# Row pitch of the activations, and four layouts of the weights' high part in a two-layer hybrid backbone

## The chip, the cores and the metric

One NeuronCore of a Trainium2 chip runs the whole program. The metric is the device time of one execution in microseconds (us); less is better. The engines that matter here are TensorE (PE, with its weight loads shown apart as PEld), VectorE (DVE) and ScalarE (ACT). SyncE (SP) and GpSimd (POOL) issue the DMAs.

## The reference

Two layers, run over 128 context tokens and 256 latent tokens (384 together) with a model width of 1024 and an FFN width of 2816. Everything is float32. Cut to what matters:

```python
def swiglu(h, wg, wu, wd):
    return (jax.nn.silu(h @ wg) * (h @ wu)) @ wd

def trunk_layer(x, m, ...):
    h = rmsnorm(x, g[0]) * (1 + m[:, :, 0, 1]) + m[:, :, 0, 0]
    x = x + 0.5 * m[:, :, 0, 2] * rmsnorm(swiglu(h, wg[0], wu[0], wd[0]), g[1])
    h = rmsnorm(x, g[2]) * (1 + m[:, :, 1, 1]) + m[:, :, 1, 0]
    p = h @ w_in
    ...                      # Fourier, Hyena and attention heads on the columns of p
    y = jnp.concatenate([y_f, y_h, y_a], axis=-1) @ w_out
    x = x + m[:, :, 1, 2] * rmsnorm(y, g[3])
    h = rmsnorm(x, g[4]) * (1 + m[:, :, 2, 1]) + m[:, :, 2, 0]
    x = x + 0.5 * m[:, :, 2, 2] * rmsnorm(swiglu(h, wg[1], wu[1], wd[1]), g[5])
```

So each layer has two FFNs, one before and one after the mixers; these are the four FFN stages that the change speaks of: (layer 0, n = 0), (layer 0, n = 1), (layer 1, n = 0), (layer 1, n = 1), in this order.

## The kernel before

All tokens lie along the free dimension, 384 of them, and features along the 128 partitions. `h_hi` and `h_lo` hold 8 rows (k = 0 to 7) of 386 values in each partition: 384 tokens and two columns for the shift vectors. `hid_hi` and `hid_lo` hold the FFN activations, 22 rows of 384.

A product of float32 accuracy is made of three matmuls in the float32r format, which keeps fewer bits: each operand is split into a high part and the low rest. The helper `three` (lines 539 to 541) issues high times high, then the same high weights with the low activations, then low weights with the high activations, all into one PSUM bank. Each of the three loads its own 128 x 128 weights.

The weights come in units. A gate or up unit has 8 chunks of 128 columns (1024), one for each k; a down unit has 11 (1408). SP's queue brings a unit into one of four `w_raw` buffers. ScalarE copies it into `w_hi`, which rounds it (`hi_part`, line 973), VectorE subtracts that from the raw values into `w_lo`, in the place of the raw ones (`lo_part`, line 1246), and then PE may use it. `units_done` frees the buffers: unit u + 4 is loaded when PE has done unit u. ScalarE's and VectorE's order is written out by hand: in gate/up, two high and two low parts per output tile stand between the steps that scale the gate, apply SiLU, multiply by up and split the result into `hid_hi` and `hid_lo`. An FFN stage has 44 gate and up units and 16 down units. The first four units of a stage are worked through k by k, as the rows of h become ready; from unit 4 on, PE takes one unit after another.

The input projection (16 units, 14 output tiles) and the output projection (8 units) use the same helper with h. Norms, modulation (the w_mod matmuls of line 548) and the mixers lie between.

Of the kernel before, what the change touches and what calls it, by code (L numbers as in the profile page):

```python
# [20 lines left out]
TB = T + 2  # L21
CTX, LAT = slice(0, NCTX), slice(NCTX, T)
# [34 lines left out]
ROWS_AT = 0  # L57
MIX_PIECES = 8
# [130 lines left out]
def build(nc, x_in, c_in, w_mod, vecs, b_mod, w_gu, w_dn, w_in, w_out, consts, feats, tneg, fhead, fpar,  # L189
# [4 lines left out]
    with ctx:  # L194
# [15 lines left out]
        h_hi, h_lo = sb("h_hi", [P, KT, TB], F32R), sb("h_lo", [P, KT, TB], F32R)  # L210
# [38 lines left out]
        prj = at("prj", [P, INT, PADT], F32, sc_at + 18432)  # L249
        mo[0] = sc_at + 18432 + INT * PADT * 4  # L250
# [25 lines left out]
        assert early[0] + 5 * NLAT * 4 + 2 * T * 4 <= sc_at + 18432  # L276
# [7 lines left out]
        fo = [sc_at + 18432]  # L284
# [106 lines left out]


# [140 lines left out]
        def _(pe):  # L533
            mm = nc.tensor.matmul

            def three(out, s, wn, k, rhs_hi, rhs_lo, first, last):

                c = slice(k * P, (k + 1) * P)
                mm(out, w_hi[:, wn, c], rhs_hi, start=first, stop=False)  # L539
                mm(out, w_hi[:, wn, c], rhs_lo, start=False, stop=False)  # L540
                return mm(out, w_lo[s][:, c], rhs_hi, start=False, stop=last)  # L541
# [107 lines left out]
            def first_units(layer, n, base, banks):  # L649

                def one(u, k):
                    last = three(bank[banks[u]][:, 0:TB], (base + u) % RAW, (base + u) % HIS, k, h_hi[:, k, :],
                                 h_lo[:, k, :], k == 0, k == KT - 1)
                    if k == KT - 1:
                        last.then_inc(units_done.sem, 1)
# [39 lines left out]
            def ffn(layer, n):  # L695
                first = ROUNDS - 1 - jobs_in(layer, n)

                def body(i, job):
                    for u in range(4):
# [6 lines left out]
                        for k in range(KT):  # L706
                            last = three(out, unit % RAW, unit % HIS, k, h_hi[:, k, :], h_lo[:, k, :], k == 0,
                                         k == KT - 1)
# [18 lines left out]
                for i in range(0, KT // 2):  # L727
                    for u in range(4):
# [15 lines left out]
            def project_in(layer):  # L744
                def tile_of(unit, tile, ks, first, last_):
# [144 lines left out]
            def project_out(layer):  # L890
                for i in range(0, OUTT // 4):
                    for u in range(4):
# [3 lines left out]
                        for k in range(KT):  # L896
# [3 lines left out]
                            last = three(bank[DOWN[u % 2]][:, 0:T], unit % RAW, unit % HIS, k, h_hi[:, k, 0:T],  # L900
# [13 lines left out]
        def _(act):  # L914
# [50 lines left out]
            def hi_part(layer, unit):  # L965
# [7 lines left out]
                A(w_hi[:, unit % HIS, 0:n], w_raw[unit % RAW][:, 0:n], ACT.Copy).then_inc(unit_hi.sem, 1)  # L973
# [46 lines left out]
            def ffn(layer, n):  # L1020
                def tile_steps(j):
# [12 lines left out]
                    A(hid_hi[:, j, :], hm[:, half, :], ACT.Copy).then_inc(hid_hi_done.sem, 1)  # L1034
# [134 lines left out]
        def _(dve):  # L1169
# [70 lines left out]
            def lo_part(layer, unit):  # L1240

                if layer * UNITS + unit >= DEPTH * UNITS:
# [3 lines left out]
                TT(w_lo[unit % RAW][:, 0:n], w_raw[unit % RAW][:, 0:n], w_hi[:, unit % HIS, 0:n],  # L1246
                   ALU.subtract).then_inc(unit_lo.sem, 1)
# [115 lines left out]
            def ffn(ch, layer, n):  # L1363
                first = ROUNDS - 1 - jobs_in(layer, n)

                def tile_steps(j):
# [35 lines left out]
                    TT(hid_lo[:, j, :], hm[:, half, :], hid_hi[:, j, :], ALU.subtract).then_inc(hid_lo_done.sem, 1)  # L1402
# [295 lines left out]
```

## Time and profile before

| what | value |
|---|---|
| median of the runs (2; 1646.35 to 1647.71 us) | 1647.03 us |
| span of the profiled execution | 1642.3 us |
| PE busy | 1575.9 us, 96% |
| PEld (weight loads) busy | 1458.5 us, 89% |
| VectorE busy | 868.3 us, 53% |
| ScalarE busy | 664.4 us, 40% |
| mean DMA rate | 158 GB/s |

The profile is one execution. A matmul's busy time overlaps its neighbours', as it is pipelined; the distance from one start to the next is the pace. A weight load overlaps the matmul before it. The chain that ended last is followed back from the last instruction. The granted clock is given in shares of 2.4 GHz. The low and high parts of the weights stand at lines 1246 and 973.

### The profile page before, as it was taken

The numbers are of one execution on the slowest core, as the hardware profiler recorded it, in microseconds if no ns is written. First come the engines' busy times: TensorE is split into PE (matmuls) and PEld (weight loads), VectorE is DVE, ScalarE is ACT, GpSimd is POOL, SyncE is SP. The second block draws the span as 40 slices with busy tenths as digits, with TensorE's granted clock in tenths as the row PEclk, the third lists the DMA queues.
The fourth block names the chain that finished last, engine by engine and source line by source line (L and its number), as shares of the span: only waits on it lengthen the run. The fifth ranks groups of instructions, "written<-read, shape, count | busy, mean of one in ns | idle before, by whom it ended". The sixth has DMA issues, their size and how long they took to land.

```text
span 1642.3 us, 23113 instructions
## 1 busy us (share of the span) xinstructions
PE 1575.9 (96%) x9394; PEld 1458.5 (89%) x9394; DVE 868.3 (53%) x1587; ACT 664.4 (40%) x1116; POOL 17.7 (1%) x39
## 2 busy tenths in 40 slices
PE   6999999999988999999999999999998899999997
PEld 2699989998866899989999998999896589999997
DVE  5365445326685665545346554533667656555433
ACT  2443334334445543434344333333452654443431
POOL 0000000001000000000000000000000000000000
PEclk8999999999999999999999999999999999999998
DMA  7744774346301533474353367534550053333431
GB/s 277 293 139 128 286 292 165 125 166 238 131 1 55 181 124 128 143 281 136 128 185 116 129 258 290 200 126 165 196 193 2 16 190 129 121 124 128 136 125 73
DMA packets 68730, 259.47 MB, mean 158 GB/s; under 512 B 9037, under 2 KB 10094, under 8 KB 68240
## 3 DMA queue, kind: packets, MB, share of 16 engines
q1 hardware_dynamic: 63344, 240.30, 41.7%
q0 software_dynamic: 3328, 15.60, 2.4%
q10 hardware_dynamic: 1952, 2.10, 0.5%
q8 instruction: 74, 1.21, 0.3%
q14 instruction: 32, 0.26, 0.1%
HBM read 251.42 MB, written 6.55 MB: 157 GB/s over the span
## 4 chain that ended last, share of the span: by engine, by line
PE 86%; DVE 9%; DMA 2%; ACT 2%; issue 1%; ACTq 0%; DVEq 0%
PE bank L539 25%; PE bank L541 25%; PE bank L540 25%; PE bank L548 3%; PE bank L886 1%; DVE x L1357 1%; DVE y L1355 1%; DVE h_lo L1296 1%; PE bank L848 1%; PE bank L599 1%; PE bank L771 1%; DMA w_raw<-w_gu 1%; DVE w_lo L1246 1%; PE bank L638 1%; DVE sb_s L1540 1%
## 5 line engine op out<-in xcount | busy, mean ns | idle before, releaser
L539 PE MATMUL bank<-h_hi,w_hi 128*128 128x386 f32 (+1 forms) x1760 | 604.2, 343 | 9.6 <-DVE h_lo L1296 6.8
L1246 DVE TENSOR_TENSOR w_lo<-w_raw,w_hi 128x1024 fp32r<-128x1024 f32 (+2 forms) x288 | 373.5, 1297 | 451.3 <-ACT w_hi L973 449.8
L541 PE MATMUL bank<-h_hi,w_lo 128*128 128x386 f32 (+1 forms) x1760 | 596.3, 339 | 0.0
L540 PE MATMUL bank<-h_lo,w_hi 128*128 128x386 f32 (+1 forms) x1760 | 595.8, 339 | 0.0
L973 ACT ACTIVATE w_hi<-w_raw 128x1024 fp32r<-128x1024 f32 (+2 forms) x288 | 321.2, 1116 | 430.6 <-DMA w_raw<-w_dn 190.0
L539 PEld LDWEIGHTS bank<-h_hi,w_hi 128*128 128x128 f32 x1760 | 332.0, 189 | 29.5 <-issue 14.4
L540 PEld LDWEIGHTS bank<-h_lo,w_hi 128*128 128x128 f32 x1760 | 332.8, 189 | 0.0
L541 PEld LDWEIGHTS bank<-h_hi,w_lo 128*128 128x128 f32 x1760 | 332.3, 189 | 0.0
L540 PE MATMUL bank<-hid_lo,w_hi 128*128 128x384 f32 x704 | 236.6, 336 | 0.0
L541 PE MATMUL bank<-hid_hi,w_lo 128*128 128x384 f32 x704 | 236.5, 336 | 0.0
L539 PE MATMUL bank<-hid_hi,w_hi 128*128 128x384 f32 x704 | 236.5, 336 | 0.0
L1027 ACT ACTIVATE sg<-sg,gate_b 128x128 f32<-128x128 f32 (+1 forms) x176 | 70.6, 448 | 164.8 <-DVE sg L1384 164.8
L539 PEld LDWEIGHTS bank<-hid_hi,w_hi 128*128 128x128 f32 x704 | 132.4, 188 | 0.0
L541 PEld LDWEIGHTS bank<-hid_hi,w_lo 128*128 128x128 f32 x704 | 132.3, 188 | 0.0
L540 PEld LDWEIGHTS bank<-hid_lo,w_hi 128*128 128x128 f32 x704 | 132.3, 188 | 0.0
L1389 DVE COPY up_b<-bank 128x2 f32<-128x2 f32 x88 | 13.9, 158 | 174.0 <-PE bank L541 174.0
L1034 ACT ACTIVATE hid_hi<-hm 128x384 fp32r<-128x384 f32 x88 | 46.3, 526 | 109.4 <-DVE hm L1396 109.4
L548 PE MATMUL bank<-w_m,csil 128*32 128x256 f32 x1152 | 79.5, 420 | 10.9 <-ACT csil L932 7.5
L548 PEld LDWEIGHTS bank<-w_m,csil 128*32 128x32 f32 x1152 | 36.0, 119 | 47.3 <-issue 15.7
L1396 DVE SCALAR_TENSOR_TENSOR hm<-hm,up_b,sg 128x128 f32<-128x128 f32 (+1 forms) x176 | 65.8, 415 | 6.0 <-ACT sg L1027 3.3
L1402 DVE TENSOR_TENSOR hid_lo<-hm,hid_hi 128x384 fp32r<-128x384 f32 x88 | 48.6, 552 | 2.4 <-ACT hid_hi L1034 2.4
L1384 DVE TENSOR_TENSOR sg<-bank,rstd 128x384 f32<-128x384 f32 x88 | 48.2, 548 | 0.0
(185 smaller groups left out, 989.9 us busy)
## 6 DMA issues: line engine op xcount, KB each, us to landing
w_raw<-w_gu SPq DMA_DIRECT2D x176, 512.0 KB, 3.5
w_m<-w_mod SPq DMA_DIRECT2D x144, 512.0 KB, 6.2
w_raw<-w_dn SPq DMA_DIRECT2D x64, 704.0 KB, 4.0
w_raw<-w_in SPq DMA_DIRECT2D x26, 512.0 KB, 3.7
w_raw<-w_out SPq DMA_DIRECT2D x16, 512.0 KB, 3.5
cst<-consts POOLq DMA_DIRECT2D x8, 688.0 KB, 8.8
spc<-spec POOLq DMA_DIRECT2D x8, 576.0 KB, 5.2
spec<-f_spec POOLq DMA_DIRECT2D x2, 1280.0 KB, 9.3
```

Of the source, the lines that this page charges most:

```text
L539: mm(out, w_hi[:, wn, c], rhs_hi, start=first, stop=False)
L540: mm(out, w_hi[:, wn, c], rhs_lo, start=False, stop=False)
L541: return mm(out, w_lo[s][:, c], rhs_hi, start=False, stop=last)
L548: last = mm(bank[to][32 * j:32 * j + 32, 0:256], csil[:, kt, :], w_m[:, kt % MSLOT, 256 * j:256 * j + 256], start=kt == 0, stop=kt == KT - 1)
L599: last = mm(bank[o % 5][:, :], f_cst[:, kt * 640 + j * P:kt * 640 + (j + 1) * P], src[:, 1 + kt, :], start=kt == 0, stop=kt == 1)
L973: A(w_hi[:, unit % HIS, 0:n], w_raw[unit % RAW][:, 0:n], ACT.Copy).then_inc(unit_hi.sem, 1)
L1027: last = A(sg[:, half, c], sg[:, half, c], ACT.Silu, bias=gate_b[:, half, s:s + 1])
L1034: A(hid_hi[:, j, :], hm[:, half, :], ACT.Copy).then_inc(hid_hi_done.sem, 1)
L1246: TT(w_lo[unit % RAW][:, 0:n], w_raw[unit % RAW][:, 0:n], w_hi[:, unit % HIS, 0:n], ALU.subtract).then_inc(unit_lo.sem, 1)
L1384: TT(sg[:, half, :], bank[GATE[half]][:, 0:T], rstd[:, :], ALU.mult).then_inc(gate_scaled.sem, 1)
L1396: last = STT(out=hm[:, half, c], in0=hm[:, half, c], scalar=up_b[:, half, s:s + 1], in1=sg[:, half, c], op0=ALU.add, op1=ALU.mult)
L1402: TT(hid_lo[:, j, :], hm[:, half, :], hid_hi[:, j, :], ALU.subtract).then_inc(hid_lo_done.sem, 1)
```

## The change

The rows of `h_hi`, `h_lo`, `hid_hi` and `hid_lo` lie 400 values (1600 bytes) apart in place of 386 (1544 bytes) and 384 (1536 bytes). To make room, a stretch of scratch is cut from 18432 to 17408 bytes.

In an FFN stage the chunks of a unit's high part are interleaved in groups of g: the first column of each chunk of the group, then the second of each, and so on, so that a chunk's 128 columns lie g values apart. g is 2 in layer 0, 1 in the first stage of layer 1 and 4 in its second. Of a down unit's 11 chunks those that fill no group make a smaller one (1 chunk for g = 2, 3 chunks for g = 4). ScalarE writes in that order, VectorE reads in it, and PE loads the weights with the step g. The low part stays as it was, and so do the projections. In the stages (layer 0, n = 1) and (layer 1, n = 0) all three matmuls also read their rows of activations from the last column to the first and write the bank in the same way, so that the result lies as before.

```diff
+ROW = 400
+MIX_FRONT = 17408
-        h_hi, h_lo = sb("h_hi", [P, KT, TB], F32R), sb("h_lo", [P, KT, TB], F32R)
+        h_hi, h_lo = sb("h_hi", [P, KT, ROW], F32R), sb("h_lo", [P, KT, ROW], F32R)
-        offset[0] = sc_at + 18432
+        offset[0] = sc_at + MIX_FRONT
-        hid_hi, hid_lo = sb("hid_hi", [P, FT, T], F32R), sb("hid_lo", [P, FT, T], F32R)
+        hid_hi, hid_lo = sb("hid_hi", [P, FT, ROW], F32R), sb("hid_lo", [P, FT, ROW], F32R)
...
+        FORMS = {(0, 0): (2, 1), (0, 1): (2, -1), (1, 0): (1, -1), (1, 1): (4, 1)}
+
+        def form(layer, unit):
+
+            for n in range(2):
+                if B_GU[n] <= unit < B_GU[n] + U_GU + U_DN:
+                    return FORMS[layer, n]
+            return (1, 1)
+
+        def runs(unit, g):
+
+            k = size(unit) // P
+            return [(0, k // g, g)] + ([(k // g * g, 1, k % g)] if k % g else [])
+
+        def chunk(layer, unit, k):
+
+            g, way = form(layer, unit)
+            for first, q, r in runs(unit, g):
+                if first <= k < first + q * r:
+                    at_ = (first + (k - first) // r * r) * P + (k - first) % r
+                    return slice(at_, at_ + (P - 1) * r + 1, r)
+
+        def high(layer, unit):
+
+            g, way = form(layer, unit)
+            out = []
+            for first, q, r in runs(unit, g):
+                c = slice(first * P, (first + q * r) * P)
+                hi = w_hi[:, unit % HIS, c].rearrange("p (q c r) -> p q r c", q=q, r=r)
+                raw = w_raw[unit % RAW][:, c].rearrange("p (q r c) -> p q r c", q=q, r=r)
+                lo = w_lo[unit % RAW][:, c].rearrange("p (q r c) -> p q r c", q=q, r=r)
+                out.append((raw, hi, lo))
+            return out
...
-            def three(out, s, wn, k, rhs_hi, rhs_lo, first, last):
-
-                c = slice(k * P, (k + 1) * P)
-                mm(out, w_hi[:, wn, c], rhs_hi, start=first, stop=False)
-                mm(out, w_hi[:, wn, c], rhs_lo, start=False, stop=False)
-                return mm(out, w_lo[s][:, c], rhs_hi, start=False, stop=last)
+            def three(out, layer, unit, k, rhs_hi, rhs_lo, first, last):
+
+                hi = w_hi[:, unit % HIS, chunk(layer, unit, k)]
+                if form(layer, unit)[1] < 0:
+                    out, rhs_hi, rhs_lo = out[:, ::-1], rhs_hi[:, ::-1], rhs_lo[:, ::-1]
+                mm(out, hi, rhs_hi, start=first, stop=False)
+                mm(out, hi, rhs_lo, start=False, stop=False)
+                return mm(out, w_lo[unit % RAW][:, k * P:(k + 1) * P], rhs_hi, start=False, stop=last)
...
-                A(w_hi[:, unit % HIS, 0:n], w_raw[unit % RAW][:, 0:n], ACT.Copy).then_inc(unit_hi.sem, 1)
+                for raw, hi, lo in high(layer, unit):
+                    last = A(hi, raw, ACT.Copy)
+                last.then_inc(unit_hi.sem, 1)
...
-                TT(w_lo[unit % RAW][:, 0:n], w_raw[unit % RAW][:, 0:n], w_hi[:, unit % HIS, 0:n],
-                   ALU.subtract).then_inc(unit_lo.sem, 1)
+                for raw, hi, lo in high(layer, unit):
+                    last = TT(lo, raw, hi, ALU.subtract)
+                last.then_inc(unit_lo.sem, 1)
```

On ScalarE, at the end of the first gate/up stage, where the first down units are prepared, stood before (w_raw_56 to w_raw_59 are the four raw buffers):

```order
L1027 ACTIVATE sg<-sg,gate_b 128x128
L1027 ACTIVATE sg<-sg,gate_b 128x256
L973 ACTIVATE w_hi<-w_raw_56 128x1408
L1034 ACTIVATE hid_hi<-hm 128x384
L973 ACTIVATE w_hi<-w_raw_57 128x1408
```

Now there stands:

```order
L1067 ACTIVATE sg<-sg,gate_b 128x128
L1067 ACTIVATE sg<-sg,gate_b 128x256
L1012 ACTIVATE w_hi<-w_raw_56 128x5x2x128
L1012 ACTIVATE w_hi<-w_raw_56 128x128
L1074 ACTIVATE hid_hi<-hm 128x384
L1012 ACTIVATE w_hi<-w_raw_57 128x5x2x128
L1012 ACTIVATE w_hi<-w_raw_57 128x128
```

Each down unit is two instructions, ten interleaved chunks and the eleventh; nothing has changed its place. On VectorE, at the same place of the program, stood before:

```order
L1396 SCALAR_TENSOR_TENSOR hm<-hm,up_b,sg 128x256
L1246 TENSOR_TENSOR w_lo_52<-w_raw_56,w_hi 128x1408
L1402 TENSOR_TENSOR hid_lo<-hm,hid_hi 128x384
L1246 TENSOR_TENSOR w_lo_53<-w_raw_57,w_hi 128x1408
L1383 COPY gate_b<-bank 128x2
```

Now there stands:

```order
L1437 SCALAR_TENSOR_TENSOR hm<-hm,up_b,sg 128x256
L1287 TENSOR_TENSOR w_lo_52<-w_raw_56,w_hi 128x1280
L1287 TENSOR_TENSOR w_lo_52<-w_raw_56,w_hi 128x128
L1443 TENSOR_TENSOR hid_lo<-hm,hid_hi 128x384
L1287 TENSOR_TENSOR w_lo_53<-w_raw_57,w_hi 128x1280
L1287 TENSOR_TENSOR w_lo_53<-w_raw_57,w_hi 128x128
L1424 COPY gate_b<-bank 128x2
```

The split is the same as on ScalarE. In the three stages with g over 1 there are 48 more instructions on each of the two engines. The order of PE's, SP's and POOL's instructions is as before.

## Rows read from the trace of the kernel before

**Rows 1.** Page: the span; busy time, share of the span and instructions by engine.

```profile
span 1642.3 us, 23113 instructions
PE 1575.9 (96%) x9394; PEld 1458.5 (89%) x9394; DVE 868.3 (53%) x1587; ACT 664.4 (40%) x1116; POOL 17.7 (1%) x39
```

**Rows 2.** Page, the chain that ended last: shares of the span by engine, then by line.

```profile
PE 86%; DVE 9%; DMA 2%; ACT 2%; issue 1%; ACTq 0%; DVEq 0%
PE bank L539 25%; PE bank L541 25%; PE bank L540 25%; PE bank L548 3%; PE bank L886 1%; DVE x L1357 1%; DVE y L1355 1%; DVE h_lo L1296 1%; PE bank L848 1%; PE bank L599 1%; PE bank L771 1%; DMA w_raw<-w_gu 1%; DVE w_lo L1246 1%; PE bank L638 1%; DVE sb_s L1540 1%
```

**Rows 3.** Timeline, PE, last gate/up stage (start us, us, engine, line, operation, operands).

```profile
1383.71 0.34 PE L539 MATMUL bank<-h_hi,w_hi 128*128 128x386 f32 x1
...
1515.56 0.34 PE L539 MATMUL bank<-h_hi,w_hi 128*128 128x386 f32 x1
```

**Rows 4.** Timeline, PE, last down stage: its first matmul and its last unit's first.

```profile
1537.04 0.33 PE L539 MATMUL bank<-hid_hi,w_hi 128*128 128x384 f32 x1
...
1622.84 0.34 PE L539 MATMUL bank<-hid_hi,w_hi 128*128 128x384 f32 x1
```

**Rows 5.** Timeline, PE, output projection of layer 0: 21 steps in its last unit.

```profile
544.23 0.34 PE L540 MATMUL bank<-h_lo,w_hi 128*128 128x384 f32 x1
...
547.92 0.34 PE L540 MATMUL bank<-h_lo,w_hi 128*128 128x384 f32 x1
```

**Rows 6.** Timeline, weight loads and matmuls as the last gate/up stage begins.

```profile
1344.24 0.19 PEld L539 LDWEIGHTS bank<-h_hi,w_hi 128*128 128x128 f32 x1 [1.66 <-DVE h_lo L1296]
1344.35 0.19 PEld L540 LDWEIGHTS bank<-h_lo,w_hi 128*128 128x128 f32 x1
1344.24 0.44 PE L539 MATMUL bank<-h_hi,w_hi 128*128 128x386 f32 x1 [1.18 <-DVE h_lo L1296]
1344.52 0.34 PE L540 MATMUL bank<-h_lo,w_hi 128*128 128x386 f32 x1
```

**Rows 7.** Timeline, weight loads of fp32 passes that stream 512 columns (attention).

```profile
508.34 2.79 PE L886 MATMUL bank<-prob_t,vtok 128*64 128x512 f32 x6 [1.67 <-ACT prob_t L1116]
509.25 0.14 PEld L886 LDWEIGHTS bank<-prob_t,vtok 128*64 128x64 f32 x1 [0.29 <-issue]
509.68 0.14 PEld L886 LDWEIGHTS bank<-prob_t,vtok 128*64 128x64 f32 x1 [0.29 <-issue]
```

**Rows 8.** Stretches of the FFN stages: busy us (x instructions) by engine, granted clock, DMA.

```profile
core 0: us, PE busy (x) PEld busy (x) DVE busy (x) ACT busy (x) POOL busy (x), PEclk, DMA share, GB/s
275.77:367.30 91.53, 91.53 (x532) 91.53 (x530) 31.87 (x33) 32.05 (x41) 0.00 (x0) 1.00 0.42 143
...
1344.24:1537.20 192.96, 191.61 (x1103) 189.63 (x1104) 116.39 (x220) 83.49 (x129) 0.00 (x0) 1.00 0.38 130
1537.20:1628.72 91.52, 91.52 (x531) 91.52 (x530) 28.34 (x28) 29.00 (x38) 0.00 (x0) 1.00 0.31 103
```

**Rows 9.** Lines by form: low and high parts of 1024 and 1408 columns (busy us, mean ns).

```profile
L1246 DVE TENSOR_TENSOR w_lo<-w_raw,w_hi 128x1024 fp32r<-128x1024 f32 x218 | 266.5, 1223 | 249.9 <-ACT w_hi L973 248.9
L1246 DVE TENSOR_TENSOR w_lo<-w_raw,w_hi 128x1408 fp32r<-128x1408 f32 x64 | 104.0, 1625 | 199.6 <-ACT w_hi L973 199.6
L973 ACT ACTIVATE w_hi<-w_raw 128x1024 fp32r<-128x1024 f32 x218 | 229.9, 1055 | 237.3 <-DMA w_raw<-w_gu 187.0 <-DMA w_raw<-w_in 27.8 <-DMA w_raw<-w_out 21.6
L973 ACT ACTIVATE w_hi<-w_raw 128x1408 fp32r<-128x1408 f32 x64 | 88.4, 1382 | 192.2 <-DMA w_raw<-w_dn 190.0 <-DVEq L1275 2.2
```

**Rows 10.** Timeline, last gate/up stage: low parts of units 4 and 5, their first matmuls.

```profile
1365.26 1.22 DVE L1246 TENSOR_TENSOR w_lo<-w_raw,w_hi 128x1024 fp32r<-128x1024 f32 x1
1368.67 1.22 DVE L1246 TENSOR_TENSOR w_lo<-w_raw,w_hi 128x1024 fp32r<-128x1024 f32 x1 [0.39 <-ACT w_hi L973]
1366.62 0.41 PE L539 MATMUL bank<-h_hi,w_hi 128*128 128x386 f32 x1
1370.95 0.34 PE L539 MATMUL bank<-h_hi,w_hi 128*128 128x386 f32 x1
```

More of the change, by code:

```diff
@@ L282, in build @@
         stat = at("stat", [P, 3, 4, QPK], F32, ss_at + 4096)
-        fo = [sc_at + 18432]
+        fo = [sc_at + MIX_FRONT]
         def fx(name, shape):
@@ L651, in one @@
                 def one(u, k):
-                    last = three(bank[banks[u]][:, 0:TB], (base + u) % RAW, (base + u) % HIS, k, h_hi[:, k, :],
-                                 h_lo[:, k, :], k == 0, k == KT - 1)
+                    last = three(bank[banks[u]][:, 0:TB], layer, base + u, k, h_hi[:, k, 0:TB],
+                                 h_lo[:, k, 0:TB], k == 0, k == KT - 1)
                     if k == KT - 1:
@@ L706, in body @@
                         for k in range(KT):
-                            last = three(out, unit % RAW, unit % HIS, k, h_hi[:, k, :], h_lo[:, k, :], k == 0,
+                            last = three(out, layer, unit, k, h_hi[:, k, 0:TB], h_lo[:, k, 0:TB], k == 0,
                                          k == KT - 1)
@@ L738, in ffn @@
                             f = part * (FT // 2) + k
-                            last = three(bank[DOWN[half]][:, 0:T], unit % RAW, unit % HIS, k, hid_hi[:, f, :],
-                                         hid_lo[:, f, :], f == 0, f == FT - 1)
+                            last = three(bank[DOWN[half]][:, 0:T], layer, unit + 4 * i, k, hid_hi[:, f, 0:T],
+                                         hid_lo[:, f, 0:T], f == 0, f == FT - 1)
                         last.then_inc(units_done.sem, 1)
@@ L749, in tile_of @@
                     for n_, k in enumerate(ks):
-                        last = three(bank[tile % 4][:, 0:TB], unit % RAW, unit % HIS, n_, h_hi[:, k, :], h_lo[:, k, :],
+                        last = three(bank[tile % 4][:, 0:TB], layer, unit, n_, h_hi[:, k, 0:TB], h_lo[:, k, 0:TB],
                                      first and n_ == 0, last_ and n_ == len(ks) - 1)
@@ L899, in project_out @@
                                 pe.wait_ge(cat_lo.sem, cat_lo.at(layer, 8))
-                            last = three(bank[DOWN[u % 2]][:, 0:T], unit % RAW, unit % HIS, k, h_hi[:, k, 0:T],
+                            last = three(bank[DOWN[u % 2]][:, 0:T], layer, unit + 4 * i, k, h_hi[:, k, 0:T],
                                          h_lo[:, k, 0:T], k == 0, k == KT - 1)
@@ L1033, in tile_steps @@
                         act.wait_ge(f_stored.sem, f_stored.at(DEPTH - 1, 48))
-                    A(hid_hi[:, j, :], hm[:, half, :], ACT.Copy).then_inc(hid_hi_done.sem, 1)
+                    A(hid_hi[:, j, 0:T], hm[:, half, :], ACT.Copy).then_inc(hid_hi_done.sem, 1)
                 for j in range(FT):
@@ L1401, in tile_steps @@
                     dve.wait_ge(hid_hi_done.sem, hid_hi_done.at(layer, tile + 1))
-                    TT(hid_lo[:, j, :], hm[:, half, :], hid_hi[:, j, :], ALU.subtract).then_inc(hid_lo_done.sem, 1)
+                    TT(hid_lo[:, j, 0:T], hm[:, half, :], hid_hi[:, j, 0:T], ALU.subtract).then_inc(hid_lo_done.sem, 1)
                 for j in range(FT):
```

8 lines of the change are left out of this document (4 added, 4 removed).

## The prediction

> **What bounds the kernel now.** I read the page's busy shares first. PE is busy 1575.9 of 1642.3 us; VectorE and ScalarE are busy about half of the span and less [rows 1]. The chain that ended last is PE for 86%, 75% of it in three lines, L539 to L541, the helper three() [rows 2]. So the time is the number of three()'s matmuls times the distance from one start to the next. Their recorded 0.34 us is no pace, since neighbours overlap. The code gives their number: an FFN stage has 44 gate and up units of 24 and 16 down units of 33, so 1056 + 528. Four stages, two input projections (336 each) and two output projections (192 each) make 7392.
>
> Next, the timeline for the pace. In the last gate/up stage 744 matmuls lie between the two rows of [rows 3]: (1515.56 - 1383.71) / 744 = 0.1772 us each, streaming 386 columns out of h. In the last down stage 495 lie between the rows of [rows 4]: (1622.84 - 1537.04) / 495 = 0.1733 us, with 384 columns out of the FFN activations. In the output projection 384 columns are read out of h: 21 steps between the rows of [rows 5], (547.92 - 544.23) / 21 = 0.1757 us. At the full clock of 2.4 GHz, which was granted in the FFN stages [rows 8], 384 columns are 0.160 us and 386 are 0.1608 us. So there are 13.3 ns on top of the columns for the activations, whose rows are 1536 bytes apart, and 15.7 to 16.4 ns for h, whose rows are 1544 bytes apart. With equal columns the row address alone changes the pace by 2.4 ns. A stream at one column per cycle feels where its row lies.
>
> Third, the weight load, which overlaps the matmul before it. After an idle stretch it can be seen bare: the first load starts at 1344.24, the second at 1344.35, when the first weights are in; from then on each load starts as the matmul before it starts [rows 6]. So a load takes 0.106 to 0.11 us (0.28 from the first matmul to the second, less the even pace of 0.174; or from load to load). I use 0.108; it has 0.065 us to spare under a matmul of 0.173 us. It would have to grow by 60% before PE saw it.
>
> **The change part by part.** The order of matmuls, DMAs and waits is unchanged; PE, SP and POOL issue what they issued. Four things can move time.
>
> *Rows 1600 bytes apart.* All rows of h now start at a multiple of 64 bytes, as those of the activations did already. I take the pace of the activations plus two columns, 0.1733 + 0.0008 = 0.1742 us. Then 4224 + 672 matmuls of 386 columns gain 3.0 ns each, 14.9 us, and the 384 of the output projections 2.4 ns each, 0.9 us: **-15.8 us**. If the length of 386 columns, and not the address, makes the uneven pace, the gain is about 0. If rows must lie 512 bytes apart or a multiple of that, as the old 1536 do and 1600 don't, the 2112 down matmuls lose what the output projection shows, 2.4 ns each: +5.1 us. Bounds -15.8 and +5.1; I take the first, for the activations' pace is the nearest row and an even one.
>
> *The high weights in another order.* Each load of a high chunk reads 128 values that lie 8 bytes apart in layer 0 (both stages), 16 bytes apart in the last stage, and 12 for its last three down chunks. Each chunk is loaded twice per k, before the first and the second of the three matmuls. No load in the trace has a step. From below: nothing, the 0.065 us cover it. From above I take the half pace that the trace does have: a pass of a full fp32 matmul streams 512 columns in 0.43 us [rows 7], 0.84 ns a column against 0.45 in three(), so a reader that is fed half as well takes twice as long. A load twice as long is 0.216 us, no longer hidden, and costs 0.216 - 0.174 = 41.4 ns before a gate/up matmul and 42.3 before a down one. For 16 bytes I take this upper end: four times the stretch of memory for the same 128 values, in an engine whose pace already moves by 2.4 ns with the address alone. That is 44 x 8 x 2 = 704 loads in gate/up, 29.1 us, and 16 x 8 x 2 = 256 in down, 10.8 us: **+39.9 us**, all of it in the last stage. For 8 and 12 bytes I take 0, since a load up to 60% longer stays hidden; the upper end is 2112 x 42 ns = 88 us.
>
> On this the Trainium skill (Advanced Engine Details and Errata, SBUF Cachelines) says that memory is read in lines of 16 bytes and that two hits on a line are needed to hide the access. By it a step of 8 bytes costs nothing and one of 16 does; it gives no size, and no run here shows it yet.
>
> *Rows and bank read backwards.* In the second stage of layer 0 and the first of layer 1, 2 x 1584 matmuls stream their rows from the end and write the bank from its end. No row shows it. From below 0; from above the half pace, 0.322 us instead of 0.1733, +0.149 x 3168 = +471 us. I take **0**: neighbouring values are still read one after another, so each access serves as many as before.
>
> *ScalarE and VectorE.* ScalarE writes the high part with the step, VectorE reads it, and the 48 down units of three stages are split into two instructions on each. By [rows 9] ScalarE needs (1382 - 1055) / 384 = 0.85 ns and VectorE (1625 - 1223) / 384 = 1.05 ns a value, on top of 0.18 and 0.15 us. The split costs 48 x 0.18 and 48 x 0.15 us, in down stages where both engines are busy a third of the time [rows 8]: 0. If the 16-byte step halves both engines, a gate/up unit takes 0.87 us more on ScalarE and 1.07 on VectorE. Over 44 units of the last stage VectorE would go from 116.4 to 163 us of 193: still not the bound. It shows at the stage's start alone, where unit 4's low part ends at 1366.48 and PE begins it at 1366.62, and unit 5's ends at 1369.89 for 1370.95 [rows 10]: there the later weights come through, **+1 us** once, 2 us in each of three stages at most.
>
> Sum against the profiled execution: 1642.3 - 15.8 + 39.9 + 0 + 1 = 1667.4 us. The median shown, 1647.03, lies 4.8 us above that span, for what lies around it: **1672 us**, 1.5% slower, less than the about 2% that a measurement of this kernel can tell from no change.
>
> **The rivals.**
> A. *All loads stay hidden.* For it: 0.065 us of cover and an engine that may take its 128 values at one per access anyway. Then the rows alone act: 1647 - 15.8 = 1631 us. It decides from the point where a 16-byte load takes no more than 0.173 us.
> B. *Loads take turns from the stream.* The 13.3 ns beyond the columns would be what a packed load takes; spread r times as wide it takes r times. The uneven pace of h speaks for a stream that is disturbed, the evenness of the down stages for a fixed amount. 2048 loads of step 2 cost 13.3 ns (27.3 us), 960 of step 4 cost 40 (38.4), 96 of step 3 cost 26.7 (2.6): 68.3 - 15.8 on 1647 is 1700 us. Against it stands the Trainium skill (SBUF — State Buffer, Who interferes with whom): moving operand and weights are read through two ports of their own. By that rule B would cost nothing.
> C. *Reading backwards runs at half pace.* 1672 + 471 = 2143 us. For it: a stream at one column per cycle has nothing to spare. The Trainium skill (Advanced Engine Details and Errata, PSUM Cachelines) says that any pattern in PSUM that is not contiguous slows matmuls much. A backward row might count as such; it keeps pairs together, which the page asks for, so I give it little.
> D. *Backward rows pay a small price*, as h did for its odd start: 3 ns x 3168 = 9.5 us, 1682 us.
> E. *The overhead falls*: if wider loads disturbed the stream less, 13.3 ns on 7392 matmuls are there to be won, 98 us; a third of it gives 1614 us.
>
> **How the numbers follow.** Chances: my forecast 0.33, A 0.29, B 0.15, C 0.12, D 0.06, E 0.05. The likeliest gives 1672, with its own range of 1660 to 1693 (pitch gain from all to less than none). The range takes in A, B and D as well and leaves out C and E: 1626 to 1702. Slower than 1680 us: B, C, half of D and a third of the forecast (no pitch gain), 0.41. Faster than 1614: E, 0.05. Within 2%: the rest, 0.54.
>
> **What would show it.** By the timeline of the changed kernel: starts 0.174 us apart in gate/up of layer 0 and in the input projections (else the pitch did not act); 0.173 in all down stages but the last; backward stages equal to forward ones (else C or D); in the last stage two steps of 0.216 and one of 0.174 in every three (0.174 throughout is A). B shows as 0.187 in layer 0's first stage. VectorE or ScalarE as the releaser of PE within a stage would make the whole account wrong.

## The result, and the profile after

The changed kernel takes 1710.36 us (median of 2 runs, 1709.24 to 1711.47) against 1647.03: 1.040 times as long, 95% interval 1.038 to 1.042. It is slower, and above the forecast's upper end of 1702. (One of the ten executions of e2_pitch, a kernel further down, took 4448.8 us where the others took 1641.79 to 1649.76; its ratio leaves that one out.)

The page of the changed kernel (the lines that answer to [rows 1, 2]; the three lines of `three` are now L577 to L579, and the last three rows are the page's groups of its weight loads in gate/up and the projections):

```profile
span 1707.5 us, 23209 instructions
PE 1637.0 (96%) x9394; PEld 1520.9 (89%) x9394; DVE 921.3 (54%) x1635; ACT 737.9 (43%) x1164; POOL 17.8 (1%) x39
...
PE 86%; DVE 8%; ACT 2%; DMA 2%; issue 1%; ACTq 0%; DVEq 0%
...
L577 PEld LDWEIGHTS bank<-h_hi,w_hi 128*128 128x128 f32 x1760 | 379.5, 216 | 32.7 <-issue 15.5
L578 PEld LDWEIGHTS bank<-h_lo,w_hi 128*128 128x128 f32 x1760 | 386.5, 220 | 0.0
L579 PEld LDWEIGHTS bank<-h_hi,w_lo 128*128 128x128 f32 x1760 | 338.9, 193 | 0.0
```

The span grew by 65.2 us and PE's busy time by 61.1. VectorE grew by 53.0 and ScalarE by 73.5, but neither took a larger share of the chain than before. So the end is still set by PE, and the question is in which stage its pace changed. Stretches of the changed kernel, as in [rows 8]: the first down stage, the last gate/up stage, the last down stage:

```profile
core 0: us, PE busy (x) PEld busy (x) DVE busy (x) ACT busy (x) POOL busy (x), PEclk, DMA share, GB/s
276.19:368.78 92.59, 92.59 (x531) 92.59 (x530) 33.06 (x47) 34.64 (x56) 0.00 (x0) 1.00 0.42 142
1353.47:1585.97 232.50, 231.24 (x1103) 229.00 (x1104) 150.90 (x222) 123.50 (x130) 0.00 (x0) 1.00 0.32 108
1585.97:1693.87 107.90, 107.90 (x532) 107.90 (x530) 42.23 (x42) 45.77 (x53) 0.00 (x0) 1.00 0.26 88
```

Against [rows 8] the last gate/up stage went from 192.96 to 232.50 us and the last down stage from 91.52 to 107.90: 55.9 us of the 65.2 lie in the stage with the 16-byte step. The first down stage (8-byte step) went from 91.53 to 92.59. The granted clock is 1.00 in these stretches, before and after, so none of it is the clock.

The timeline of weight loads in the last gate/up stage of the changed kernel shows how it is lost (start us, us, engine, line, operation):

```profile
1400.54 0.31 PEld L577 LDWEIGHTS bank<-h_hi,w_hi 128*128 128x128 f32 x1
1400.75 0.33 PEld L578 LDWEIGHTS bank<-h_lo,w_hi 128*128 128x128 f32 x1
1400.98 0.21 PEld L579 LDWEIGHTS bank<-h_hi,w_lo 128*128 128x128 f32 x1
1401.18 0.31 PEld L577 LDWEIGHTS bank<-h_hi,w_hi 128*128 128x128 f32 x1
```

From one load's start to the next it is 0.21, 0.23 and 0.20 us (over the stage the medians are 213, 233 and 195 ns, 641 in all), where three matmuls took 3 x 0.1772 = 0.532 us [rows 3]. The low part's load, L579, is packed as before, yet its interval is 18 ns longer too.

ScalarE and VectorE in that stretch, by form (busy us, mean ns of one, idle time before and its releasers), and then what PEld waited for (total us, times, longest):

```profile
L1012 ACT ACTIVATE w_hi<-w_raw 128x1024 fp32r<-128x1024 f32 x43 | 88.0, 2047 | 27.0 <-DMA w_raw<-w_gu 24.3 <-DMA w_raw<-w_dn 2.6
L1287 DVE TENSOR_TENSOR w_lo<-w_raw,w_hi 128x1024 fp32r<-128x1024 f32 x43 | 86.6, 2015 | 34.9 <-ACT w_hi L1012 34.8
```

```profile
PEld bank L577 <- DVE h_lo L1337: 2.2, 2, 1.7
PEld bank L577 <- issue: 1.7, 2, 1.2
PEld bank L577 <- DVE w_lo L1287: 0.3, 1, 0.3
```

Both engines take nearly twice as long a unit as in [rows 9] (1055 and 1223 ns), and the weight loads wait for a low part once, for 0.3 us (the wait for `h_lo` comes as the stage begins and was there before, [rows 6]). So PE's pace here is not VectorE's or ScalarE's doing.

The paces of all stages follow, in ns from one matmul of `three` to the next. They are worked out from the starts in the trace: the median over a stage's whole units, without each unit's first step (and without a gate/up stage's first four units).

| kernel | stage 1 gu / dn | stage 2 gu / dn | stage 3 gu / dn | stage 4 gu / dn | projections in / out |
|---|---|---|---|---|---|
| before | 177.2 / 173.4 | 177.2 / 173.3 | 177.2 / 173.4 | 177.2 / 173.3 | 177.2 / 174.9 |
| changed | 177.4 / 175.4 | 178.4 / 175.1 | 178.7 / 175.5 | 214.7 / 204.3 | 177.2 / 176.4 |
| pitch alone (e2_pitch) | 177.2 / 173.6 | 177.2 / 173.6 | 177.2 / 173.6 | 177.2 / 173.6 | 177.2 / 176.4 |

(gu is gate/up, dn is down; stages 1 to 4 are the FFN stages in the order of the program. The output projection's units differ a little; the one of [rows 5] showed 175.7.)

### The profile page after: what moved, and what is told of

Its sections match the earlier page's. It is cut to its first block, busy times and chain, and to the rows that moved or that the text cites. A ratio compares the mean times of both kernels' runs of the same rounds, so it can differ in the third digit from the quotient of the medians.

```text
span 1707.5 us, 23209 instructions
## 1 busy us (share of the span) xinstructions
PE 1637.0 (96%) x9394; PEld 1520.9 (89%) x9394; DVE 921.3 (54%) x1635; ACT 737.9 (43%) x1164; POOL 17.8 (1%) x39
## 4 chain that ended last, share of the span: by engine, by line
PE 86%; DVE 8%; ACT 2%; DMA 2%; issue 1%; ACTq 0%; DVEq 0%
PE bank L577 26%; PE bank L578 25%; PE bank L579 24%; PE bank L586 3%; PE bank L924 1%; DVE x L1398 1%; DVE y L1396 1%; PE bank L886 1%; PE bank L637 1%; PE bank L809 1%; DVE h_lo L1337 1%; DVE w_lo L1287 1%; DMA w_raw<-w_gu 1%; DVE sb_s L1581 1%; DMA f_neg<-tneg 1%
## 5 line engine op out<-in xcount | busy, mean ns | idle before, releaser
L1287 DVE TENSOR_TENSOR w_lo<-w_raw,w_hi 128x1024 fp32r<-128x1024 f32 (+3 forms) x336 | 426.4, 1282 | 467.2 <-ACT w_hi L1012 466.4
L577 PE MATMUL bank<-h_hi,w_hi 128*128 128x386 f32 (+1 forms) x1760 | 625.6, 355 | 12.3 <-DVE h_lo L1337 7.3
L578 PE MATMUL bank<-h_lo,w_hi 128*128 128x386 f32 (+1 forms) x1760 | 619.3, 352 | 0.0
L579 PE MATMUL bank<-h_hi,w_lo 128*128 128x386 f32 (+1 forms) x1760 | 600.5, 341 | 0.0
L1012 ACT ACTIVATE w_hi<-w_raw 128x1024 fp32r<-128x1024 f32 (+3 forms) x336 | 398.9, 1208 | 414.6 <-DMA w_raw<-w_dn 184.6
L577 PEld LDWEIGHTS bank<-h_hi,w_hi 128*128 128x128 f32 x1760 | 379.5, 216 | 32.7 <-issue 15.5
L578 PEld LDWEIGHTS bank<-h_lo,w_hi 128*128 128x128 f32 x1760 | 386.5, 220 | 0.0
L579 PEld LDWEIGHTS bank<-h_hi,w_lo 128*128 128x128 f32 x1760 | 338.9, 193 | 0.0
L577 PE MATMUL bank<-hid_hi,w_hi 128*128 128x384 f32 x704 | 246.3, 350 | 0.0
L578 PE MATMUL bank<-hid_lo,w_hi 128*128 128x384 f32 x704 | 245.6, 349 | 0.0
L579 PE MATMUL bank<-hid_hi,w_lo 128*128 128x384 f32 x704 | 238.0, 338 | 0.0
L578 PEld LDWEIGHTS bank<-hid_lo,w_hi 128*128 128x128 f32 x704 | 156.2, 222 | 0.0
L577 PEld LDWEIGHTS bank<-hid_hi,w_hi 128*128 128x128 f32 x704 | 153.4, 218 | 0.0
L579 PEld LDWEIGHTS bank<-hid_hi,w_lo 128*128 128x128 f32 x704 | 134.9, 192 | 0.0
```

The lines of the kernel that those rows point to most:

```text
L577: mm(out, hi, rhs_hi, start=first, stop=False)
L578: mm(out, hi, rhs_lo, start=False, stop=False)
L579: return mm(out, w_lo[unit % RAW][:, k * P:(k + 1) * P], rhs_hi, start=False, stop=last)
L1012: last = A(hi, raw, ACT.Copy)
L1287: last = TT(lo, raw, hi, ALU.subtract)
```

## The experiments

Medians stand beside those of the kernel before on the same chip.

**Which part carries the loss.** Three kernels take the change apart. e1_undo16 is the changed kernel with its last stage packed again:

```diff
-        FORMS = {(0, 0): (2, 1), (0, 1): (2, -1), (1, 0): (1, -1), (1, 1): (4, 1)}
+        FORMS = {(0, 0): (2, 1), (0, 1): (2, -1), (1, 0): (1, -1), (1, 1): (1, 1)}
```

> The changed kernel with the last stage's high part packed again (step 4 becomes 1); everything else as changed. Theory L (a load of 128 values 16 bytes apart takes twice as long as a packed one and is no longer hidden): the last gate/up stage falls from 232.5 to about 193 us and the last down stage from 108.1 to about 92.7, together 55 us; the time is 1655 us, 0.5% over before. Rival T (every load takes turns from the stream in proportion to its spread): the same here, but the stages with a step of 8 bytes would then still pay 13 ns a load, 28 us in layer 0, which the trace of the changed kernel does not show (177.5 ns in its first gate/up stage). Rival V (VectorE and ScalarE, slower at that step, hold PE back): also the same time, but then waits for them should have stood in PE's last stage.

Measured: 1654.44 us against 1644.43, ratio 1.0051 (1.0035 to 1.0068). The last stage's stretches are those of the kernel before again:

```profile
1354.51:1547.39 192.88, 191.48 (x1107) 189.52 (x1104) 116.34 (x220) 83.49 (x129) 0.00 (x0) 1.00 0.40 131
1547.39:1639.06 91.67, 91.67 (x531) 91.67 (x530) 28.37 (x28) 29.08 (x38) 0.00 (x0) 1.00 0.31 103
```

e10_step16 does the reverse: the old rows, nothing backwards, only the 16-byte step in the last stage.

```diff
-        FORMS = {(0, 0): (2, 1), (0, 1): (2, -1), (1, 0): (1, -1), (1, 1): (4, 1)}
+        FORMS = {(0, 0): (1, 1), (0, 1): (1, 1), (1, 0): (1, 1), (1, 1): (4, 1)}
-        h_hi, h_lo = sb("h_hi", [P, KT, ROW], F32R), sb("h_lo", [P, KT, ROW], F32R)
+        h_hi, h_lo = sb("h_hi", [P, KT, TB], F32R), sb("h_lo", [P, KT, TB], F32R)
-        hid_hi, hid_lo = sb("hid_hi", [P, FT, ROW], F32R), sb("hid_lo", [P, FT, ROW], F32R)
+        hid_hi, hid_lo = sb("hid_hi", [P, FT, T], F32R), sb("hid_lo", [P, FT, T], F32R)
```

> The kernel before with the 16-byte step of the last stage alone: row pitches of before, all else packed and forwards. Theory L, with the late start behind a load that was waited for: last gate/up stage about 231 us for 193, last down stage about 108 for 91.5, together +55 us, 3.3% over before. If part of the last stage's loss came from the row pitch or from what ran before it, the loss here is smaller than the 55.9 us of the changed kernel's last stage.

Measured: 1704.0 us against 1644.63, ratio 1.0359 (1.034 to 1.0378). The last stage alone is slow:

```profile
1348.79:1581.74 232.95, 231.97 (x1107) 229.83 (x1104) 150.65 (x222) 123.44 (x129) 0.00 (x0) 1.00 0.33 108
1581.74:1690.22 108.48, 108.48 (x531) 108.48 (x530) 42.45 (x42) 45.99 (x53) 0.00 (x0) 1.00 0.26 87
```

Against [rows 8] that is 40.0 + 17.0 = 57.0 us, and the median moved by 59.4. So the 16-byte step costs its 56 to 57 us at either pitch, and the rest of the change some 10 us (e1_undo16).

e2_pitch keeps the 1600-byte rows alone (all four entries of FORMS are (1, 1)).

> The kernel before with the row pitch of 1600 bytes alone: all high parts packed, nothing read backwards. Theory P (rows go at the even pace only when they lie a multiple of 512 bytes apart): gate/up 177.4 ns as before, down 175.4 instead of 173.3 ns, so 2112 x 2.1 = 4.4 us, 1652 us. Rival G, that of the prediction (a multiple of 64 bytes is enough and the gain was eaten by steps and backward reading): gate/up 174.2 ns, down 173.3, 1631 us.

Measured: 1645.39 against 1644.43 us, ratio 1.0009 (0.9997 to 1.0021). Its first down and last gate/up stretch:

```profile
276.67:368.35 91.68, 91.68 (x532) 91.68 (x530) 31.95 (x33) 32.16 (x41) 0.00 (x0) 1.00 0.41 143
1344.63:1537.55 192.92, 191.50 (x1103) 189.54 (x1104) 116.38 (x220) 83.48 (x129) 0.00 (x0) 1.00 0.39 130
```

The pitch alone gains nothing (gate/up 177.2 ns as before) and loses nearly nothing (down 173.6 instead of 173.3, output projection 176.4 instead of 174.9). Both theories of the expectation fall. The span is 0.5 us longer than that of the kernel before: neither of the forecast's bounds for this term, -15.8 and +5.1 us, but nearly the "about 0" that it named for the case that the length of 386 columns makes the uneven pace. The 175.4 ns of the changed kernel's first down stage is therefore the 8-byte step's: its stretch is 92.59 in the changed kernel and 91.68 here.

**What a spread load costs, and why more than its length.** The open question was why 960 loads of 0.213 us cost 56 us and not 40. One theory had the load set the pace in itself (L in the expectations), another that the load takes turns with the stream (T), so that the cost would follow the streamed columns. e3_steps, at the old pitch and all forwards, tries steps of 12, 32 and 16 bytes, and in the last stage shorter streams:

```diff
+        FORMS = {(0, 0): (3, 1), (0, 1): (8, 1), (1, 0): (4, 1), (1, 1): (4, 1)}
...
+                if layer == 1 and unit >= B_GU[1]:
+                    cut = slice(0, 192 if unit < B_DN[1] else 256)
+                    out, rhs_hi, rhs_lo = out[:, cut], rhs_hi[:, cut], rhs_lo[:, cut]
```

> Row pitches of before, nothing backwards. High part with step 3 (12 bytes) in the first stage, 8 (32 bytes) in the second, 4 (16 bytes) in the third and fourth; in the fourth stage all matmuls stream only 192 columns in gate/up and 256 in down, so that half of the gate and up sums and a third of the down sums are left out of the output. Theory L: step 3 near 178 ns (a load grows by less than 60%), step 4 at the 227 to 234 ns that the changed kernel showed, with the load and not the stream setting the pace: with 192 columns the matmuls ahead of which a spread load stands stay at 213 ns or more. If what counts is that each value lies in a piece of its own, step 8 costs the same as step 4; if it is the distance, a load of step 8 takes about 0.43 us. Rival T: 13.3 ns for each further packed load's worth, so step 3 gives 200 ns, step 8 about 267, and with 192 columns the pace falls with the columns to about 80 + 67 = 147 ns.

Measured: 1830.73 us (one run; 1644.43 before). Loads of the last down stage, with 256 columns, from the timeline:

```profile
1760.21 0.31 PEld L580 LDWEIGHTS bank<-hid_hi,w_hi 128*128 128x128 f32 x1
1760.42 0.33 PEld L581 LDWEIGHTS bank<-hid_lo,w_hi 128*128 128x128 f32 x1
1760.65 0.21 PEld L582 LDWEIGHTS bank<-hid_hi,w_lo 128*128 128x128 f32 x1
1760.79 0.31 PEld L580 LDWEIGHTS bank<-hid_hi,w_hi 128*128 128x128 f32 x1
```

With a third of the columns gone the two spread intervals are the same 0.21 and 0.23 us (medians 212 and 233), and only the third, which waits for a stream and not for a load, shrank, from 194 ns in the changed kernel's last down stage to 141: 53 ns, which is 128 columns at 2.4 GHz. So the price of a spread load does not depend on how many columns are streamed beside it, and taking turns is refuted. The Trainium skill (SBUF — State Buffer, Who interferes with whom) gives weights and moving rows ports of their own; these rows agree.

The sizes of the steps, from the recorded length of the first gate/up stage's loads, where they stay hidden: changed kernel (8 bytes), then this one (6 of 8 chunks at 12 bytes, 2 at 8):

```profile
L577 PEld LDWEIGHTS bank<-h_hi,w_hi 128*128 128x128 f32 x287 | 56.3, 196 | 3.3 <-issue 3.3
L579 PEld LDWEIGHTS bank<-h_hi,w_lo 128*128 128x128 f32 x287 | 54.2, 189 | 0.0
```

```profile
L580 PEld LDWEIGHTS bank<-h_hi,w_hi 128*128 128x128 f32 x285 | 67.9, 238 | 3.3 <-issue 3.3
L582 PEld LDWEIGHTS bank<-h_hi,w_lo 128*128 128x128 f32 x284 | 53.8, 189 | 0.0
```

A packed load is recorded as 189 ns, one with an 8-byte step as 196, and one with a 12-byte step as (238 x 8 - 196 x 2) / 6 = 252. On a bare packed load of 108 ns [rows 6] that makes about 115 and 171 ns (an estimate: record less the packed record's 81 ns of overlap; the 16-byte loads are on record with 309 ns and stand 213 apart, 96 less, by which the 12-byte load would take 156): both under a matmul. From 16 bytes on the load sets the pace: the interval of the first of two spread loads is 213 ns, 220 for 32 bytes (in the second stage) and, in the next kernel, 210 for 24. So the load grows with the step up to 16 bytes and hardly beyond. The Trainium skill (Advanced Engine Details and Errata, SBUF Cachelines) says that memory is read in lines of 16 bytes and needs two hits on a line; the measured order agrees with it: 8 bytes next to nothing, 12 between, 16 and more the full price.

e5_lospread gives the low part's load the step as well: in the last stage all three loads are spread, in the third the low one alone; in the first gate/up stage packed loads have 192 columns only.

```diff
+        FORMS = {(0, 0): (1, 1), (0, 1): (6, 1), (1, 0): (1, 1), (1, 1): (4, 1)}
...
+                    wide = k - k % 4
+                    if (wide + 4) * P <= size(unit):
+                        lo_at = slice(wide * P + k % 4, wide * P + k % 4 + (P - 1) * 4 + 1, 4)
```

> Row pitches of before, nothing backwards. Spread loads cost 41 ns more per three matmuls in the changed kernel than 2 x 213 + 174 ns; this asks where that stands. First gate/up stage: packed, but only 192 columns are streamed (half of these sums are left out). Second stage: high part with step 6 (24 bytes). Third stage: high part packed, the low weights' load reads with step 4 (it takes values of other columns, so the products are wrong numbers of the right size). Fourth stage: high with step 4 and low read with step 4 too. Theory B (a stream that had to wait for its load starts some 20 ns late, and the load behind it with it): fourth stage 233 ns for all three, third stage 174 + 213 + 194 = 581 per three, 194 ns on average. Rival S (each change between a packed and a spread load costs 20 ns): fourth stage 213 ns for all three, third 601 per three. Step 6 the same as 4 and 8, about 216 ns on average in gate/up. First stage: the packed load sets the pace, 108 ns by S, 128 by B.

Measured: 1758.41 us (one run; 1644.82 before). Loads of the last gate/up stage, then of the third, then of the first with 192 columns:

```profile
1450.02 0.33 PEld L581 LDWEIGHTS bank<-h_lo,w_hi 128*128 128x128 f32 x1
1450.26 0.33 PEld L587 LDWEIGHTS bank<-h_hi,w_lo 128*128 128x128 f32 x1
1450.49 0.33 PEld L580 LDWEIGHTS bank<-h_hi,w_hi 128*128 128x128 f32 x1
```

```profile
950.30 0.31 PEld L587 LDWEIGHTS bank<-h_hi,w_lo 128*128 128x128 f32 x1
950.51 0.21 PEld L580 LDWEIGHTS bank<-h_hi,w_hi 128*128 128x128 f32 x1
950.71 0.19 PEld L581 LDWEIGHTS bank<-h_lo,w_hi 128*128 128x128 f32 x1
950.88 0.31 PEld L587 LDWEIGHTS bank<-h_hi,w_lo 128*128 128x128 f32 x1
```

```profile
130.09 0.19 PEld L581 LDWEIGHTS bank<-h_lo,w_hi 128*128 128x128 f32 x1
130.20 0.19 PEld L587 LDWEIGHTS bank<-h_hi,w_lo 128*128 128x128 f32 x1
130.31 0.19 PEld L580 LDWEIGHTS bank<-h_hi,w_hi 128*128 128x128 f32 x1
```

Where all loads are spread each interval is 234 ns, not the 213 of the first one; where one in three is spread the medians are 213, 196 and 177. So the interval *behind* a spread load is some 20 ns longer than it would be: behind another spread load 233 for 213, behind a stream 196 for 177. In the last stage of the changed kernel that is 20 + 18 = 38 ns for every three matmuls. Rival S, 213 ns for all three, fell. Theory B fell in part, in that the delay would come with any load that PE waits for: packed loads under 192 columns go 112 ns apart, only 4 more than a bare load.

The starts of the matmuls put the same loss into one number for each spread load. Here are four of e10_step16's last gate/up stage:

```profile
1450.51 0.40 PE L577 MATMUL bank<-h_hi,w_hi 128*128 128x386 f32 x1
1450.75 0.39 PE L578 MATMUL bank<-h_lo,w_hi 128*128 128x386 f32 x1
1450.98 0.34 PE L579 MATMUL bank<-h_hi,w_lo 128*128 128x386 f32 x1
1451.15 0.40 PE L577 MATMUL bank<-h_hi,w_hi 128*128 128x386 f32 x1
```

Two of three steps are long (medians over the stage 235, 234 and 177 ns). In e5_lospread, where one in three is spread, one step is long (177, 178 and 232), and where all are, all are (234, 234 and 235). So a matmul with 16-byte weights takes 234 ns and one with packed weights its usual pace. 704 loads at 234 - 177 ns and 256 at 234 - 173 are 40.1 + 15.6 = 55.7 us, about what the last stage lost. Whether the load itself takes 213 ns and some 20 are lost behind it, or it takes 234, these runs do not tell; why is open as well.

**Backwards.** e4_back, at the old pitch and packed, reads the rows backwards alone in stage 1, writes the bank backwards alone in stage 2, does both in stage 3 and neither in stage 4 (1, 2, 3 and -1 are marks in FORMS).

```diff
+                if way == 2:
+                    rhs_hi, rhs_lo = rhs_hi[:, ::-1], rhs_lo[:, ::-1]
+                if way == 3:
+                    out = out[:, ::-1]
```

> Row pitches of before, all high parts packed. First stage: rows of the activations read backwards, bank written forwards; second stage: bank written backwards only (both mirror the tokens, so these stages compute something else); third stage: both; fourth stage: neither. The changed kernel showed gate/up at 178.3 and 178.8 ns where both are backwards against 177.5 where neither is, and 175.1 to 175.5 against 175.4 in down. Theory R (a row read from its last column starts in the middle of a 16-byte piece): the first and third stage cost 1 to 1.5 ns in gate/up, the second none. Rival W (the bank): the second and third cost it, the first none. If backwards ran at half pace anywhere, a stage would stand at 320 ns.

Measured: 1650.54 us (one run; 1644.43 before). Its four down stages, each from its first matmul:

```profile
278.67:372.12 93.45, 93.45 (x532) 93.45 (x531) 32.03 (x33) 32.13 (x42) 0.00 (x0) 1.00 0.41 140
760.35:852.03 91.68, 91.68 (x532) 91.68 (x531) 32.03 (x33) 32.13 (x42) 0.00 (x0) 1.00 0.41 143
1070.33:1163.77 93.44, 93.44 (x532) 93.44 (x531) 32.08 (x33) 32.32 (x42) 0.00 (x0) 1.00 0.41 141
1543.21:1634.89 91.68, 91.68 (x532) 91.68 (x531) 28.35 (x28) 29.20 (x39) 0.00 (x0) 1.00 0.31 103
```

Reading backwards costs 1.8 us a down stage (3.3 ns a matmul; 1.7 in gate/up), writing the bank backwards nothing: 91.68 in both. The Trainium skill (Advanced Engine Details and Errata, PSUM Cachelines) says that any pattern in PSUM that isn't contiguous slows matmuls much; a backward one does not, here.

So rival W fell. Theory R has the right place, but its reason is not shown: it forecast 1 to 1.5 ns in gate/up, and the down stages, whose rows of 384 values end on a whole 16-byte piece, pay twice what gate/up does.

**Address or length.** e6_row2048 puts the rows of h 2048 bytes apart (h_lo is h_hi, to have the room) and streams 384 of the 386 columns in the gate/up of stages 2 and 4; e7_row1544 is its control at the old 1544.

```diff
-        h_hi, h_lo = sb("h_hi", [P, KT, ROW], F32R), sb("h_lo", [P, KT, ROW], F32R)
+        h_hi = sb("h_hi", [P, KT, 512], F32R)
+        h_lo = h_hi
...
+                if B_GU[1] <= unit < B_DN[1]:
+                    out, rhs_hi, rhs_lo = out[:, 0:T], rhs_hi[:, 0:T], rhs_lo[:, 0:T]
```

> All packed and forwards; the activations of the FFN 1536 bytes apart as before; h's rows 2048 bytes apart. To make room the low part of h lies over its high part, so both streams read the low part and the output is wrong. In the second and fourth gate/up stage only 384 columns are streamed, which leaves out the two shift columns. Theory P (rows a multiple of 512 bytes apart go at an even pace, 13.3 ns over their columns): 174.2 ns with 386 columns, 173.3 with 384. Rival N (the 386 columns are what makes h slow): 177 ns with 386 and 173.3 to 175 with 384.

> The control for rows 2048 bytes apart: the same, low part of h over its high part, with the 1544 bytes of before. Theory P: 177 ns with 386 columns and 175.4 (as in the output projection of before) with 384. Rival N: 177 ns with 386, 173.3 with 384. If laying the low part over the high part matters by itself, it shows here.

Measured: 1639.84 and 1640.73 us (one run each; 1644.82 before; the shorter stages leave work out). Matmuls of e6_row2048, 8 steps with 386 columns and 15 with 384:

```profile
961.54 0.34 PE L581 MATMUL bank<-h_hi,w_hi 128*128 128x386 f32 x1
...
962.96 0.34 PE L580 MATMUL bank<-h_hi,w_hi 128*128 128x386 f32 x1
```

```profile
1420.07 0.33 PE L580 MATMUL bank<-h_hi,w_hi 128*128 128x384 f32 x1
...
1422.67 0.33 PE L580 MATMUL bank<-h_hi,w_hi 128*128 128x384 f32 x1
```

(962.96 - 961.54) / 8 = 0.1775 us and (1422.67 - 1420.07) / 15 = 0.1733 us. Over the stages: 386 columns 176.7 at 2048 bytes and 177.0 at 1544; 384 columns 173.3 at 2048 and 175.9 to 176.2 at 1544. Both theories were half right: 386 columns are slow at every pitch tried, and 384 columns of h go evenly at 2048 but not at 1544.

If 386 columns pay for their odd length, wider streams might go evenly. e8_wide2048 streams 388, 392, 400 and 416 columns in the four gate/up stages at 2048 bytes, e9_wide1600 384, 388, 392 and 400 at 1600 bytes with a low part of its own (the added columns are zeros).

```diff
+        NS = {(0, 0): 388, (0, 2): 392, (1, 0): 400, (1, 2): 416, (0, 1): TB, (1, 1): TB}
...
-                        out = bank[(UP if up else GATE)[half]][:, 0:TB]
+                        w_ = NS[layer, 2 * n]
+                        out = bank[(UP if up else GATE)[half]][:, 0:w_]
```

> As with rows of h 2048 bytes apart before (low part over high part, so the numbers are wrong), but gate/up streams 388, 392, 400 and 416 columns in the four stages, the ones behind 386 being zeros. 384 columns gave 173.4 to 174 ns and 386 gave 177.2 there. Theory F (a count that fills whole 16-byte pieces, a multiple of 4, goes at the even pace of 13.3 ns over its columns): 175.0, 176.7, 180.0 and 186.7 ns, so 388 columns would be faster than 386. Rival H (only a multiple of 64 bytes or more does): 388 and 392 stay at 178 ns or more and 400 and 416 are even at best.

> Rows of h 1600 bytes apart with a low part of its own, the activations of the FFN 1536 apart, all packed and forwards. Gate/up streams 384 columns in the first stage (leaves out the two shift columns, so that stage's sums lack the shift), then 388, 392 and 400, the ones behind 386 being zeros. Theory F without need of a multiple of 512 bytes: 173.6 as the down stage had with rows 1600 bytes apart, then 175, 176.7 and 180 ns. Theory P beside it: 176 ns with 384 as in the output projection, and 388 to 400 uneven and 2 to 3 ns above these.

Measured: 1659.1 and 1651.52 us (one run each; 1648.51 before). By stage:

| columns | 384 | 386 | 388 | 392 | 400 | 416 |
|---|---|---|---|---|---|---|
| ns, rows 2048 bytes apart | 173.3 | 176.7 | 176.7 | 177.4 | 180.0 | 188.2 |
| ns, rows 1600 bytes apart | 176.4 | 177.2 | 177.1 | 177.5 | 182.4 | |

Two columns more than 384 cost 3.4 ns at 2048 bytes, though they are worth 0.8; the next two cost nothing. So theory F fell (175.0 and 176.7 ns were expected for 388 and 392), and of rival H the bound of 178 ns fell. At 2048 bytes 400 columns are even again (400 / 2.4 GHz + 13.3 ns = 180.0), 416 are not (188.2 for 186.7). The fastest stream with all 386 columns of h is 176.7 ns, against 177.2 in the kernel before; 0.5 ns on 4896 matmuls would be 2.4 us (an estimate). No version here that computes the whole program beats that kernel.

## Why the prediction was wrong, point by point

The forecast was +25.1 us on the profiled span, and +65.2 were measured. Two steps of the forecast failed above all: it credited the rows' pitch with a gain that is not there (16.3 us of the difference), and it set the price of a 16-byte load too low (14.9 us). The difference, 40.1 us, has three named parts; the stretches are from each stage's first matmul to its last.

| term | forecast | measured | by |
|---|---|---|---|
| row pitch | -15.8 | +0.5 | spans of e2_pitch (1642.8) and before |
| 16-byte loads, last stage, with the wait at its start | +40.9 | +55.8 | changed against e2_pitch: 39.6 in gate/up, 16.2 in down |
| 8-byte loads and backward rows, stages 1 to 3 | 0 | +6.1 | the same: 1.6, 1.7 and 2.7 us by stage |
| not told apart | | +2.8 | between the stages and in the projections |

- **What bounds it: right.** PE does, before and after; VectorE and ScalarE doubled in the last stage, and a low part held a load back once, for 0.3 us.
- **Rows 1600 bytes apart: wrong, and this was a choice.** The forecast had named both readings (the address, or the length of 386 columns) and took the address, since the activations' pace "is the nearest row". That row differs from h's in columns, in pitch and in the tile itself. The output projection [rows 5] differs from it in pitch and tile, with equal columns, and showed 2.4 of the 3.9 ns; it said that 384 columns of h are uneven, but nothing about 386. In e2_pitch and e6_row2048 the 386 columns stay at 177.2 and 176.7 ns. And 1600 bytes were not a pitch at which even 384 columns of h go evenly (176.4 in e9_wide1600). The forecast's bound for that, +5.1, put the loss in the wrong place: the activations at 1600 bytes go at 173.6.
- **The 16-byte load: right in kind, mis-sized.** PE waits for these loads and for no packed ones, as forecast; the ends "nothing" (rival A) and "takes turns" (rival B) fell. The mis-sized step is "41.4 ns before a gate/up matmul", the load's 216 ns less the matmul's 174. It made 606 ns of three matmuls; 641 were measured, since a spread load costs 234 ns from one matmul to the next. Those 18 ns on 960 loads are 17 us; the base of 177 instead of 174 ns takes 704 x 3 ns = 2 us back. That a single interval, 213 ns, is so near 216 was in part luck: the factor of two came from fp32 passes [rows 7], which read no weights with a step, and the reason given beside it, four times the stretch of memory, does not hold, for eight times the stretch (32 bytes) costs 220 ns.
- **8 and 12 bytes hidden: right but for a small price.** The load is hidden (196 ns on record, no interval of 0.2 us), yet the stage of 8-byte loads goes 0.2 ns (gate/up) and 1.8 ns (down) slower a matmul. It was set at 0. (Its upper end, 88 us, counts 2112 loads; by the groups there are 2048 + 96 = 2144, as rival B has it.)
- **Backwards at 0: wrong by a little.** Rival C (half pace) fell. Rival D, 3 ns a matmul, came nearest: 1.7 and 3.3 ns in e4_back. In the changed kernel, with the other pitch, the third stage pays 2.7 us, and the second, where the 8-byte step comes on top, only 1.7: the two prices do not add up.
- **The range.** Its upper end, 1702, was rival B's sum with the whole pitch gain in it. With the term at 0, which the forecast itself held possible, B alone stands at 1715; the range let the unknown costs vary one by one.

## What to carry to other kernels

A weight load that grew past its matmul cost more here than the excess of twice a packed load's length, 234 ns and not 216 from one matmul to the next, so take the price from the steps between matmuls of a measured stage and not from the load's length. When one number is read from two rows that differ in two respects, the gain from changing one of them is not known; say which of the two a third row isolates. Interleaving by two 32-bit values is nearly free here, by three the load is still hidden, and by four or more it doubles, and with it, at four, the time of the engines that write and read it.

## What the runs showed of the hardware that was not expected

- **The clock fell while PE was busy, and spread loads did not slow with it.** In the last gate/up stage of e3_steps (192 columns, 16-byte loads) the granted clock was 0.50, the 1.2 GHz level, from about 1510 to 1690 us, though PE is on record as busy all that time, and 1.00 again before the stage ended:

```profile
1510.00:1690.00 180.00, 179.81 (x811) 179.40 (x810) 113.01 (x162) 94.30 (x89) 0.00 (x0) 0.50 0.31 100
1700.00:1716.00 16.00, 16.00 (x85) 16.00 (x84) 10.38 (x15) 8.38 (x8) 0.00 (x0) 1.00 0.41 140
```

  By the starts of its matmuls a step takes 222 ns in the first stretch and 194.5 in the second, so three take 0.67 and 0.58 us. The two spread loads among three are some 0.46 of the 0.58 us and would be 0.92 alone had they doubled: their time did not follow the granted clock. What brought the clock down was not tested.
- **Rows at the same pitch are not alike.** At 1600 bytes 384 columns of the activations take 173.6 ns and 384 of h 176.4. What of h makes the difference was not tried and stays open; the runs show only that 2048 bytes take it away.
- **ScalarE and VectorE double at 16 bytes and hardly at 8.** 1024 values of the high part take ScalarE 1055 ns packed, 1143 to 1175 at 8 bytes and 2047 at 16, and VectorE 1223, 1223 and 2015 ns.
